# The merge stage: branch projections by one level of Strassen's scheme, interleaved with the gate products, weight sums on GpSimd

**Profile.** One profiled execution on the slowest core, in us unless ns is written; L12 is line 12 of the kernel. 1 busy time (PEld: TensorE's weight loads), 2 busy tenths in 40 slices (PEclk: granted clock), 3 DMA queues, 4 the chain that ended last, 5 costly groups with the idle time before them and its releaser, 6 DMA issues. The chain is left out here.

```text
span 4021.3 us, 76450 instructions
## 1 busy us (share of the span) xinstructions
PE 3760.6 (94%) x30671; PEld 2697.7 (67%) x30671; DVE 2061.9 (51%) x3829; ACT 1225.8 (30%) x2696; POOL 599.7 (15%) x716
## 2 busy tenths in 40 slices
PE   7999999999979999799996889888899999999999
PEld 4555666655546666566664778787786886886774
DVE  5443343226646666456655787776443443443441
ACT  3432110105545555355553444443110110110110
POOL 2015534410000000255430100110000000000000
PEclk9999999999989999899997999999899999999999
DMA  3013233333332110122111011110433233232221
GB/s 111 27 53 111 97 96 100 105 111 86 108 93 64 33 33 27 54 53 56 48 48 42 28 39 44 37 39 24 155 95 120 74 95 104 79 106 97 75 67 37
DMA packets 279812, 288.75 MB, mean 72 GB/s; under 512 B 62139, under 2 KB 244249, under 8 KB 275878
## 3 DMA queue, kind: packets, MB, share of 16 engines
q1 hardware_dynamic: 257542, 236.56, 19.8%
q0 software_dynamic: 17168, 45.74, 3.4%
q10 hardware_dynamic: 4752, 1.57, 0.2%
HBM read 218.31 MB, written 65.49 MB: 71 GB/s over the span
## 5 line engine op out<-in xcount | busy, mean ns | idle before, releaser
L3257 PE MATMUL m_op<-m_o,m_wg 128*128 128x256 f32 (+1 forms) x1536 | 365.3, 386 | 0.0
L3257 PEld LDWEIGHTS m_op<-m_o,m_wg 128*128 128x128 f32 x1536 | 291.8, 190 | 49.9
L1580 PE MATMUL a_S<-a_kh,a_qh 96*128 96x512 f32 (+3 forms) x640 | 291.7, 540 | 13.4 <-DMA a_kh<-kT 13.4
L1981 PE MATMUL s_kn<-s_wuk,s_ckT 128*128 128x512 f32 x528 | 284.4, 620 | 0.0
L3242 PE MATMUL m_gp<-hT,m_wg 128*128 128x256 f32 (+1 forms) x1056 | 252.3, 390 | 15.0 <-DMA m_wg<-in_w_in 15.0
L1695 DVE TENSOR_REDUCE a_mx<-a_S 128x1 f32<-128x512 f32 (+3 forms) x320 | 192.6, 608 | 121.2 <-PE a_S L1580 74.8
L3242 PE MATMUL m_acc<-hT,m_ws 128*128 128x256 f32 (+1 forms) x1056 | 249.3, 386 | 0.0
L3242 PEld LDWEIGHTS m_gp<-hT,m_wg 128*128 128x128 f32 x1056 | 202.6, 192 | 52.2 <-DMA m_wg<-in_w_in 15.2
L1659 ACT ACTIVATE a_pr<-a_S,a_nm 128x512 f32<-128x512 f32 (+3 forms) x320 | 196.1, 621 | 128.1 <-DVE a_nm L1700 127.6
L3273 PE MATMUL m_acc<-m_wo,m_macc 128*128 128x512 f32 (+1 forms) x544 | 234.3, 592 | 0.0
L357 PE MATMUL z_acc<-hT,z_wg 128*128 128x424 f32 (+1 forms) x640 | 232.3, 523 | 0.7 <-ACT z_xa L746 0.7
(11 more groups left out here) (588 smaller groups left out, 7178.1 us busy)
## 6 DMA issues: line engine op xcount, KB each, us to landing
m_wg<-in_w_in SPq DMA_DIRECT2D x48, 1024.0 KB
z_wg<-in_w_in SPq DMA_DIRECT2D x27, 1024.0 KB, 6.2
s_ck<-in_cache_ckv SPq DMA_DIRECT2D x256, 64.0 KB, 1.8
zT<-z_st SPq DMA_DIRECT2D x40, 352.0 KB, 6.2
r_raw<-zT SPq DMA_DIRECT2D x48, 256.5 KB, 3.3
m_wg<-in_w_oa SPq DMA_DIRECT2D x16, 512.0 KB, 6.4
m_wg<-in_w_ob SPq DMA_DIRECT2D x16, 512.0 KB, 6.3
m_wg<-in_w_oc SPq DMA_DIRECT2D x16, 512.0 KB, 6.3
```

The costliest lines, as they stand in the source:

```text
L1580: last = nc.tensor.matmul(S[:, x, 0:cols], qh[:, h % 3, i * P:(i + 1) * P], kh[:, h % 3, c * W:c * W + cols], start=True, stop=not diag)
L1981: nc.tensor.matmul(kn[n % 3][:], ckT[:, r, q], wuk[:], start=True, stop=True).then_inc(kn_done, 1)
L3257: last = mm(op_[u % 2][:, 0:h], wg[:, s, KD + q, col * P:(col + 1) * P], o[:, k, q, half * h:(half + 1) * h], start=(q == 0), stop=(q == 3))
```

**Timings so far.**

- time, median of 3 runs: 4016.33 us (4011.19 to 4023.49)
- profiled execution, its time / its span: 4022.92 us / 4021.3 us
- mean granted TensorE clock over the span: 0.971
- busy share: TensorE matmul / weight load: 94% / 67%
- busy share: VectorE / ScalarE / GpSimd: 51% / 30% / 15%
- first matmul of the merge stage: at 2835.41 us of the span

**Computes.**

```python
g_a, g_b, g_c = jnp.split(jax.nn.sigmoid(gate_logits), N_BRANCH, axis=-1)   # gate_logits = last 3*1024 columns of h @ w_in
merged = g_a * (o_a @ p['w_oa']) + g_b * (o_b @ p['w_ob']) + g_c * (o_c @ p['w_oc'])
y = x + merged @ p['w_out']
```

**Modification.** The branch projection of a unit, too, becomes seven products, of two matmuls each, from sums of branch weights and branch tokens. The gate and branch products of a unit alternate in one order of 14, and each takes the next of eight PSUM banks in turn (the output blocks too). The units are ordered branch by branch, with the column pair as the inner loop, so that the sums of a branch's tokens serve four units in a row; branch tokens are held for two branches instead of three. All weight sums, ten a unit, move to GpSimd, and all DMA issues to SyncE. VectorE makes the token sums and combines all products; ScalarE copies three products of each kind.

```diff
-        pairs = [(g, n, k) for g in range(len(GROUPS)) for n in range(KD // 2) for k in range(3)]
-        UNIT = ((0, 1), (1, 0), (0, 0), (1, 1))
-        M3, M4, M5, M2, M1, M7, M6 = range(7)
-        bank = (gp[0], gp[1], acc[0], acc[1], acc[2], acc[3], gp[0])
+        units = [(g, k, n) for g in range(len(GROUPS)) for k in range(3) for n in range(NN)]
+        M1, M7, M6, M5, M2, M3, M4 = range(7)
+        bank = [p.ps(f"bk{i}", [P, W]) for i in range(8)]
+        ORDER = ((GATE, M1), (GATE, M7), (GATE, M6), (PROJ, M1), (PROJ, M7), (GATE, M5), (PROJ, M6), (GATE, M2), (PROJ, M5),
+                 (GATE, M3), (PROJ, M2), (GATE, M4), (PROJ, M3), (PROJ, M4))
...
             @block.sync
+                load(0)
+                inputs(0)
+                load(1)
+                inputs(1)
+                sp.dma_start(wo[:], A["w_out"][0].rearrange("(k p) n -> p k n", p=P)).then_inc(wo_in, 16)
+                for w, (g, k, n) in enumerate(units):
+                    sp.wait_ge(m_pe, NO_ * (w + 1))
+                    if w + 2 < len(units):
+                        load(w + 2)
...
             @block.gpsimd
+                def gate_sums(w):
+                    a11, a12, a21, a22, a51, a52, a53 = weights(w % 2)
+                    before = lambda m: g_.wait_ge(m_pe, NO_ * (w - 1) + at[GATE, m] + 1) if w else None
+                    g_.wait_ge(g_in[w % 2], 16 * (w // 2 + 1))
+                    before(M1)
+                    gt(a53, a11, a22, ALU.add).then_inc(ws_g, 1)
+                    before(M5)
+                    gt(a51, a11, a12, ALU.add).then_inc(ws_g, 1)
+                    g_.wait_ge(ws_g, 5 * w + 2)
+                    gt(a12, a12, a22, ALU.subtract).then_inc(ws_g, 1)
+                    before(M2)
+                    gt(a52, a21, a22, ALU.add).then_inc(ws_g, 1)
+                    g_.wait_ge(ws_g, 5 * w + 4)
+                    gt(a21, a21, a11, ALU.subtract).then_inc(ws_g, 1)
...
+                for w in range(len(units)):
+                    gate_sums(w)
+                    branch_sums(w)
...
             @block.tensor
-                def project(w, j):
-                    if u >= 2:
-                        pe.wait_ge(o_v, u - 1)
-                    for q in range(4):
-                        last = mm(op_[u % 2][:, 0:h], wg[:, s, KD + q, col * P:(col + 1) * P], o[:, k, q, half * h:(half + 1) * h],
-                                  start=(q == 0), stop=(q == 3))
+                def project(w, m):
...
+                    x = unit_use(w, at[PROJ, m])
+                    bank_free(x)
+                    lhs, rhs = {M3: (a11, b12), M4: (a22, b21), M5: (a51, b22), M2: (a52, b11), M1: (a53, b53), M7: (a12, b52), M6: (a21, b51)}[m]
+                    for q in range(HO):
+                        last = mm(bank[x % 8][:, 0:h], lhs[:, q], rhs[:, q], start=(q == 0), stop=(q == HO - 1))
+                    last.then_inc(m_pe, 1)
...
             @block.vector
-                def weight_sums(w):
-                    for out_, x, y, f in ((a51, a11, a12, ALU.add), (a52, a21, a22, ALU.add), (a53, a11, a22, ALU.add),
-                                          (a12, a12, a22, ALU.subtract), (a21, a21, a11, ALU.subtract)):
-                        tt(out_, x, y, f).then_inc(ws_v, 1)
...
+                def branch_token_sums(r):
+                    for m, dst, x, y in ((M1, b53, b11, b22), (M7, b52, b21, b22), (M6, b51, b11, b12)):
+                        if r:
+                            v.wait_ge(m_pe, NO_ * (NN * r - 1) + at[PROJ, m] + 1)
+                        tt(dst, x, y, ALU.add).then_inc(os_v, 1)
+                    v.wait_ge(os_v, 5 * r + 3)
+                    tt(b12, b12, b22, ALU.subtract).then_inc(os_v, 1)
+                    tt(b21, b21, b11, ALU.subtract).then_inc(os_v, 1)
...
+                for w, (g, k, n) in enumerate(units):
+                    add(w, GATE, M7)
+                    add(w, GATE, M6)
+                    add(w, PROJ, M7)
+                    add(w, GATE, M5)
+                    add(w, PROJ, M6)
+                    add(w, GATE, M2)
+                    add(w, PROJ, M5)
+                    add(w, GATE, M3)
+                    if n == NN - 1 and k < 2:
+                        branch_token_sums(3 * g + k + 1)
+                    add(w, PROJ, M2)
+                    add(w, GATE, M4)
+                    add(w, PROJ, M3)
+                    add(w, PROJ, M4)
+                    gated(w)
```

More of the change, by code:

```diff
@@ L3114, in merge_out_phase @@
     with Phase(nc, "m") as p:
[L3115 to L3118, removed]
+        HK, HO = KD // 2, 2
+        o = p.sb("o", [P, 2, 4, GTOK])
+        osum = p.sb("osum", [P, 3, HO, GHALF])
+        wg = p.sb("wg", [P, 2, KD + 4, 2 * P])
+        ws = p.sb("ws", [P, 3, HK, P])
+        wp = p.sb("wp", [P, 3, HO, P])
         sg = p.sb("sg", [P, 4, GHALF])
+        pr = p.sb("pr", [P, 4, GHALF])
         mc = p.sb("mc", [P, 2, GHALF])
@@ L3124, in merge_out_phase @@
         xb, yb = (xy[:, k * 2 * D:(k + 1) * 2 * D].rearrange("p (s d) -> p s d", s=2) for k in range(2))
[L3125 to L3128, removed]
+        bank = [p.ps(f"bk{i}", [P, W]) for i in range(8)]
+        g_in, w_in, o_in, x_in, stored = p.sems("g"), p.sems("w"), p.sems("o_in"), p.sems("x_in"), p.sems("st")
         wo_in = p.sem("wo_in")
-        m_pe, mc_a, c_v, h_v, ws_v = (p.sem(n) for n in ("mpe", "mca", "cv", "hv", "wsv"))
-        g_a, o_pe, o_v, m_v, y_pe, y_v = (p.sem(n) for n in ("ga", "ope", "ov", "mv", "ype", "yv"))
+        m_pe, mc_a, c_v, h_v, os_v, ws_g, wp_g = (p.sem(n) for n in ("mpe", "mca", "cv", "hv", "osv", "wsg", "wpg"))
+        g_a, s_v, m_v, y_pe, y_v = (p.sem(n) for n in ("ga", "sv", "mv", "ype", "yv"))
         w_d = A["w_in"][0].rearrange("(k p) n -> p k n", p=P)
@@ L3134, in merge_out_phase, with blocks, done_blocks, unit_use @@
         branches = (oaT, obT, ocT)
-        pairs = [(g, n, k) for g in range(len(GROUPS)) for n in range(KD // 2) for k in range(3)]
-        PG = 3 * KD // 2
-        PER = 4 * PG
-        UNIT = ((0, 1), (1, 0), (0, 0), (1, 1))
-        M3, M4, M5, M2, M1, M7, M6 = range(7)
-        bank = (gp[0], gp[1], acc[0], acc[1], acc[2], acc[3], gp[0])
+        NN = KD // 2
+        units = [(g, k, n) for g in range(len(GROUPS)) for k in range(3) for n in range(NN)]
+        PG = 3 * NN
+        M1, M7, M6, M5, M2, M3, M4 = range(7)
+        GATE, PROJ = range(2)
+        ORDER = ((GATE, M1), (GATE, M7), (GATE, M6), (PROJ, M1), (PROJ, M7), (GATE, M5), (PROJ, M6), (GATE, M2), (PROJ, M5),
+                 (GATE, M3), (PROJ, M2), (GATE, M4), (PROJ, M3), (PROJ, M4))
+        NO_ = len(ORDER)
+        COPIED = (M1, M5, M2)
+        PARTS = {M1: (), M7: (C11,), M6: (C22,), M5: (C11,), M2: (C22,), M3: (C12, C22), M4: (C21, C11)}
+        at = {x: j for j, x in enumerate(ORDER)}
+        copies = [sum(m in COPIED for _, m in ORDER[:j + 1]) for j in range(NO_)]
+        adds = [sum(len(PARTS[m]) for _, m in ORDER[:j + 1]) for j in range(NO_)]
+        NCOPY, NADD = copies[-1], adds[-1]
+        def blocks(g):
+            t0, h = GROUPS[g]
+            return [(t, min(P, t0 + 2 * h - t)) for t in range(t0, t0 + 2 * h, P)]
+        order = [(g, t, n) for g in range(len(GROUPS)) for t, n in blocks(g)]
+        NY = len(order)
+        def done_blocks(g):
+            return sum(len(blocks(x)) for x in range(g))
+        def unit_use(w, j):
+            return NO_ * w + 2 * done_blocks(w // PG) + j
+        def out_use(i, c):
+            return NO_ * PG * (order[i][0] + 1) + 2 * i + c
+        uses = {unit_use(w, j): (w, j, None) for w in range(len(units)) for j in range(NO_)}
+        uses.update({out_use(i, c): (None, None, i) for i in range(NY) for c in range(2)})
         def weights(s):
@@ L3160, in tokens, with branch_tokens @@
             return [*(two(t) for t in (*raw, hT[:, 0:HK, b:b + h], hT[:, HK:KD, b:b + h])), last]
[L3162 to L3171, removed]
+        def branch_tokens(r):
+            h, u = GROUPS[r // 3][1], r % 2
+            raw = (o[:, u, 0:HO, 0:h], o[:, u, 0:HO, h:2 * h], o[:, u, HO:, 0:h], o[:, u, HO:, h:2 * h])
+            return [*raw, *(osum[:, k, :, 0:h] for k in range(3))]
         def rows(a, b, t, n):
@@ L3178, in _, with inputs, load @@
             def _(sp):
[L3179 to L3182, removed]
+                def inputs(r):
+                    g, k = divmod(r, 3)
+                    t0, h = GROUPS[g]
+                    sp.dma_start(o[:, r % 2, :, 0:2 * h], branches[k].rearrange("n p t -> p n t")[:, :, t0:t0 + 2 * h]).then_inc(o_in[r % 2], 16)
+                def load(w):
+                    g, k, n = units[w]
+                    s = w % 2
                     c0 = GATE0 + k * D + n * 2 * P
@@ L3185, in _, with residual @@
                     sp.dma_start(wg[:, s, KD:], w_o[k][:, :, n * 2 * P:(n + 1) * 2 * P]).then_inc(w_in[s], 16)
-                    if w == 4:
```

(262 more changed lines are left out.)

15 lines of the change are left out of this document (6 added, 9 removed).

**Forecast.** TensorE's matmuls alone were taken to bound the merge stage: 4016.3 us, less 42.7 us for fewer branch matmuls, plus 4 us lost at the start, gave 3978 us, with a range of 3966 to 3996.

**Effect.** The kernel now needs 1.1% less time.

The changed kernel takes 3972.86 us (median of 5 runs, 3966.38 to 3989.04), the kernel before 4020.49 us (median of the 5 runs beside it). The ratio is 0.9893 with a 95% interval of 0.9871 to 0.9915: 43 us less, and between 34 and 52 (the two medians lie 47.6 us apart, inside that interval).

What follows compares the result with a forecast made beforehand.

Steps and rivals of the forecast that it cites:

- TensorE bounds the merge stage: Merge stage: TensorE alone bounds it, with only matmuls in the chain of waits from 2835.41 us to the last output block.
- The sum: Merge units: 14 branch matmuls for 16, 31.1 us saved in units of 256 columns, 11.6 in those of 288, together 42.7.
- The sums and additions stay beside the path: Merge units: VectorE works about 10 us of 18.1, GpSimd some 10 us, each sum ready several us before its product.
- Sums of branch tokens: Three times a group in the merge stage: some 3.4 us more on VectorE, which catches up before a bank is wanted.
- About 4 us lost at the start: Merge stage start: the first product, which read raw weights before, waits about 4 us for GpSimd's sums.
- Nothing at the end: End of the kernel: the forecast had no term here; only the start was said to lose.
- The slower end: Merge units: GpSimd's sums take twice as long, ten passes 18 us, units 20.5 us, kernel 4080 us; chance of slower 0.05.

**Why the prediction was right.**

The main cause of the outcome: a merge unit (one pair of output columns times one branch, 48 in the stage) gives TensorE 84 matmul records instead of 88, two for each matmul, and TensorE never waits in this stage once it has begun, before or after. From the first merge matmul to the last the stage went from 1176.7 to 1133.7 us, 43.0 us less; with two branch matmuls put back in each unit and everything else kept, the kernel took 4016.82 us, that of before 4020.2 beside it.

- **TensorE bounds the merge stage.** Right. It is busy for 1176.63 of 1176.66 us before and for 1133.64 of 1133.66 after, from its first merge matmul to its last, at a granted clock of 1.00 after the first unit's start, and there the chain of waits is nothing but matmuls.
- **The sum: four records less in 36 units of 256 columns at 0.216 us and in 12 units of 288 at 0.2425 us, 42.7 us.** Right to a few tenths: 43.0 us measured. The units went from 19.00 to 18.13 us and from 21.34 to 20.37.
- **The sums and additions stay beside the path.** Right. VectorE and GpSimd are busy for half of the time each, and no matmul waits for either after the first product. With all weight sums put back on VectorE the kernel took 3975.26 us against 3972.86, so the move to GpSimd isn't where the gain comes from.
- **Sums of branch tokens, three times a group some 3.4 us on VectorE, after which it catches up.** The catching up held, the size didn't: the five sums that were read took 5.2 us, and 3.2 with GpSimd idle, because VectorE and GpSimd slow each other (below). It cost nothing: no matmul waited for it.
- **About 4 us lost at the start.** Too much: the wait for the first sum, made by GpSimd in 1.40 us, put the first matmul 1.9 us later after the issue of the weights than before. TensorE had waited 15.0 us for its first matmul in the kernel before and 16.9 us in the one after, and the granted clock was then at 0.50, the lower of its two levels (1.2 GHz). The first unit, which starts near that clock (0.55 over its first 6.6 us before, 0.67 over its first 8.0 us after, then 1.00), lost nothing more: it took 21.04 us against 22.18 before. That is 0.3 us more than a later unit saved, and these are the 0.3 between 42.7 and 43.0.
- **Nothing at the end.** The sum had no term for it, and 4.0 us were gained there: the span now ends 5.2 us after the last matmul and not 9.2. With the last group's stores issued by GpSimd again it was 5.9 us, so the issuing engine of those explains 0.7; the rest lies behind the landing of the last store, and its cause stays open.
- **The slower end: GpSimd's sums twice as long because it shares SBUF with a busier VectorE, 20.5 us a unit, 4080 us.** It didn't come, and sharing was not the danger: ten sums took 10.2 us of a unit of 18.1, against 10.0 in a unit where none collided, and in the unit that was read they were done about 9 us before the product that needs the last of them (the two lines below: the sum ends at 2923.37 us, the product starts at 2932.38). That a GpSimd with twice the work bounds the stage is shown, and dearer than put: with ten sums more a unit took 21.2 us and the kernel 4116.95 us. The working was loose, too: twice 10 us is 20, not 18, and 18 us would still have fitted into 18.1.

```profile
2922.64 0.73 POOL L3283 TENSOR_TENSOR m_wg<-m_wg 128x256 f32<-128x256 f32 x1
```

```profile
2932.38 1.03 PE L3343 MATMUL m_bk<-m_osum,m_wg 128*128 128x256 f32 x4
```

That the total came out within 5 us is in part luck. Start and end were together 6 us better than forecast; the kernel before, taken at 4016.3 us, came to 4020.49 beside the result, 4 us the other way; and single runs of the changed kernel spread over 23 us. What bears the prediction out is the stage itself, 43.0 us against 42.7, and the run with the two matmuls put back.

**What to carry to other kernels.**

Where the chain of waits shows one engine end to end with no idle time, reckon the change in its count of instructions times the time of one, taken from the same stage; here that came out within 0.3 us of 43. Of all other work that the change adds, ask first whether it still fits beside that engine, by the sum of its durations in a unit against the unit's length: 10 of 18 us fitted (GpSimd), 15 of 18 fitted (VectorE with all weight sums; its records overlap a little, so it was busy for 140 of 200 us), 21 of 18 didn't (GpSimd doubled). An engine to which work was moved needn't be the reason for a gain: put the work back and see.

**What the runs showed of the hardware that was not expected.**

VectorE and GpSimd slow each other, but only in some operations. The timeline of the kernel after, where five branch-token sums of VectorE (both inputs in SBUF) meet weight sums of GpSimd (the first line of each fence has an operation from before or after the meeting):

```profile
2974.36 0.41 DVE L3469 TENSOR_TENSOR m_sg<-m_sg,m_bk 128x256 f32<-128x256 f32 x1
2974.69 2.96 DVE L3437 TENSOR_TENSOR m_osum<-m_o 128x512 f32<-128x512 f32 x3
2977.68 1.10 DVE L3439 TENSOR_TENSOR m_o<-m_o 128x512 f32<-128x512 f32 x1
2978.70 1.21 DVE L3440 TENSOR_TENSOR m_o<-m_o 128x512 f32<-128x512 f32 x1
```

```profile
2974.06 0.72 POOL L3275 TENSOR_TENSOR m_wp<-m_wg 128x256 f32<-128x256 f32 x1
2974.74 1.22 POOL L3277 TENSOR_TENSOR m_wp<-m_wg 128x256 f32<-128x256 f32 x1
2976.04 1.06 POOL L3279 TENSOR_TENSOR m_wg<-m_wg 128x256 f32<-128x256 f32 x1
2977.06 1.17 POOL L3281 TENSOR_TENSOR m_wp<-m_wg 128x256 f32<-128x256 f32 x1
2978.31 1.05 POOL L3283 TENSOR_TENSOR m_wg<-m_wg 128x256 f32<-128x256 f32 x1
```

With GpSimd idle in the stage (the kernel with the sums on VectorE) the same five sums run like this:

```profile
2982.13 1.89 DVE L3434 TENSOR_TENSOR m_osum<-m_o 128x512 f32<-128x512 f32 x3
2984.05 0.69 DVE L3436 TENSOR_TENSOR m_o<-m_o 128x512 f32<-128x512 f32 x1
2984.66 0.68 DVE L3437 TENSOR_TENSOR m_o<-m_o 128x512 f32<-128x512 f32 x1
```

A sum of 0.69 us became one of 1.0 to 1.2 us, and a GpSimd sum of 0.72 us one of 1.05 to 1.22. VectorE's additions that read one input from PSUM stayed at 0.42 us throughout. With GpSimd's sums doubled, in the group from 3160 to 3415 us, VectorE lost far more than GpSimd: its operations that multiply gate and branch and add up, both inputs in SBUF, took 1.0 to 1.1 us on the mean in place of 0.42, and the GpSimd sums beside them (128x256) 0.8 to 0.9 in place of 0.73. The Trainium skill, "SBUF — State Buffer", section "SBUF: two separate sides", says that VectorE with two SBUF inputs and a GpSimd operation that reads SBUF take turns at a shared pair of ports, whoever comes first holding it for a whole instruction. Which operations collide agrees with this trace. Of the length, the trace shows less than that: alone, VectorE's five sums took 3.2 us (2982.13 to 2985.34) and the four GpSimd sums beside them would take 4 x 0.72 = 2.9, together 6.1 us one after another, and they were done in 5.2 us (2974.69 to 2979.91), so not the whole of every recorded duration excludes the other engine.

For two-input sums of 512 elements GpSimd took 1.27 us and VectorE 0.685, a ratio of 1.85. The Trainium skill, "GPSIMD Engine Reference", section "Engine selection", gives about 2 for such operations, and the ratio in this trace is near it.
